# The token half moves outside the sum over tiles in the dense units of a two-layer encoder

## The chip, the cores and the metric

The kernel runs on one core of one Trainium2 chip, in one launch. The metric is the device time of that launch in microseconds, the median of several runs. The profile is that of one execution of the same program; its times count from the start of its span.

## The reference

One inference step of a two-layer hybrid encoder. 512 prompt tokens and 32 new tokens of another sequence go through the same weights, so the kernel treats them as 544 tokens of width 1024. All data are fp32. Each layer, cut to what matters here:

```
hn = rmsnorm(x)
parts = split(hn @ w_in)              # 23 column blocks: q, k, v, gates, ...
mix = concat(delta rule, window attention, latent attention, short conv)
x = x + mix @ w_out
x = x + square(relu(rmsnorm(x) @ mlp_w1)) @ mlp_w2      # 1024 -> 4096 -> 1024
x = x + (p @ ple_w_proj) * sigmoid(rmsnorm(x) @ ple_w_gate)
```

The result is the normed x and the new states and caches of both sequences.

## The kernel before

**Layout.** Activations lie feature-major: tile k of x holds features 128k to 128k + 127 on the partitions and 544 tokens along the free axis. `ha` (hidden_a) and `hb` (hidden_b) hold the two inputs of the dense products, eight tiles each, every tile as two fp32r halves: part 0 is the rounded value and part 1 what the rounding left.

**Dense units.** The weights come as 105 units per layer. A unit is one output tile: 128 output features, eight tiles of 128 x 128 weights, 512 KB. SyncE loads it into `raw` (two buffers), ScalarE rounds it to `whi` (w_high, L626), GpSimd writes the rest `wlo` (w_rest, L541), two buffers each. TensorE then sums over eight tiles k and three products (high x part 0, high x part 1, rest x part 0). One matmul takes at most half of the tokens, HALF = 272, so each sum is made twice, h = 0 and h = 1, in two banks of PSUM (`psum_p`): 8 x 3 x 2 = 48 matmuls for a unit. Two pairs of banks alternate between units. VectorE reads both banks of a finished unit with one instruction (L1154, L1161 and others), once `proj` has counted the unit's last matmul.

**Order on the engines.** It is written out by hand: each engine runs its own list in program order and waits for semaphores that the others raise. `product` (L1297) makes a unit in one piece; `unit_part` (L1314) makes it in PARTS = 4 pieces, between which the attention's small matmuls stand. `between` is a call that a product makes half way through, with small matmuls of other work.

**`ready`.** A stage's first unit does not wait for the whole of its input. It is given `ready(k)`, a wait on TensorE just before tile k is first used. These units have it: the first of a layer (L1508, for `normed`, VectorE's L896 on hidden_a); the first output projection (L1561, tiles in the order 6, 7, 4, 5, 2, 3, 0, 1, the last ones from L902 on hidden_b); the first of the MLP (L1567, for L896 again); the first over hidden_b of each of four MLP groups (L1573, for `hidden`: VectorE's L1161, L1163, L901 and L902 make one tile of hidden_b from one finished unit); and the first gate product (L1587). Behind the first unit of three of the stages, TensorE sums the squares for the norm (L1294, plain fp32).

**The MLP.** Four groups (GROUPS), each of eight units over hidden_a that give the eight tiles of hidden_b, then eight units over hidden_b that are added to x. The last tile of hidden_b is made from the unit that TensorE finishes just before it starts over hidden_b.

Of the kernel before, what the change touches and what calls it, by code (L numbers as in the profile page):

```python
# [24 lines left out]
P = 128  # L25
DEPTH = 2
D = 1024
KT = D // P
SEQ, DEC = 512, 32
TOK = SEQ + DEC  # L30
HALF = TOK // 2
# [27 lines left out]
RAW, SPLIT = 2, 2  # L59
# [116 lines left out]
PARTS = 4  # L176
# [34 lines left out]
def build(nc, w_units, w_kv, params, consts, x_t, p_t, conv_state, ckv_cache, kpe_cache, k_cache, v_cache,  # L211
          s_state, sconv_state, y_t, gdn_s_p, gdn_s_s, conv_p, conv_s, swa_k_p, swa_k_s, swa_v_p, swa_v_s,
          ckv_p, ckv_s, kpe_p, kpe_s, sconv_p, sconv_s):
    with ExitStack() as ctx:
# [7 lines left out]
        def place(name, shape, dtype=F32, at=None):  # L222
            size = 4
            for s in shape[1:]:
                size *= s
            offset = top[0] if at is None else at
            if at is None:
                top[0] += up32(size)
            ends.append(offset + size)
            return nc.alloc_sbuf_tensor_at(name, list(shape), dtype, offset=offset), offset  # L230

        x, _ = place("x", [P, KT, TOK])
        ha, a_at = place("hidden_a", [P, KT, 2, TOK], F32R)
        hb, b_at = place("hidden_b", [P, KT, 2, TOK], F32R)
        raw, _ = place("raw", [P, RAW, D])
        whi, _ = place("w_high", [P, SPLIT, D], F32R)
        wlo, _ = place("w_rest", [P, SPLIT, D], F32R)
# [65 lines left out]
        pp = ctx.enter_context(nc.psum_tensor("psum_p", [P, 4, 512], F32))  # L303
# [118 lines left out]
        def slot(o):  # L422

            return 0 if N_PRE <= o < N_IN else o % 2
# [11 lines left out]
        def mark(ins, sig):  # L436

            ins.then_inc(sig.sem, 1)
            sig.made += 1
# [847 lines left out]
        def _(pe):  # L1287
# [9 lines left out]
            def product(l, u, o, rhs, order, ready=None, g=0, between=None, cols=lambda k: slice(k * P, (k + 1) * P)):  # L1297

                b, s = slot(o), u % SPLIT
                pe.wait_ge(*lo_done.at(l, u + 1 + g * 2 * KT))  # L1300
                pe.wait_ge(*freed.at(l, (o - 1 if o > 1 else 0) + g * 2 * KT))
                for n, k in enumerate(order):
                    if between is not None and n == len(order) // 2:
                        between()
                    if ready is not None:
                        ready(k)
                    for z, (w, part) in enumerate(((whi, 0), (whi, 1), (wlo, 0))):
                        for h in range(2):
                            ins = pe.matmul(pp[:, 2 * b + h, 0:HALF], w[:, s, cols(k)],  # L1309
                                            rhs[:, k, part, h * HALF:(h + 1) * HALF],  # L1310
                                            start=(n == 0 and z == 0), stop=(n == len(order) - 1 and z == 2))
                mark(ins, proj)

            def unit_part(l, u, part):  # L1314

                if part == 0:
                    pe.wait_ge(*lo_done.at(l, u + 1))
                    pe.wait_ge(*freed.at(l, u))
                per = KT // PARTS
                for k in range(per * part, per * (part + 1)):  # L1320
                    for z, (w, half) in enumerate(((whi, 0), (whi, 1), (wlo, 0))):
                        for h in range(2):
                            ins = pe.matmul(pp[:, h, 0:HALF], w[:, u % SPLIT, k * P:(k + 1) * P],  # L1323
                                            ha[:, k, half, h * HALF:(h + 1) * HALF],
                                            start=(k == 0 and z == 0), stop=(k == KT - 1 and z == 2))
                if part == PARTS - 1:
                    mark(ins, proj)

# [171 lines left out]
            with pe.Fori(0, DEPTH) as l:  # L1500
                for u in range(N_PRE):
                    for item, *a in HOOKS[2 * u - 2] if u else []:

                        if item == "rope":
                            pe.wait_ge(*roped.at(l, a[0] + 1))
                        elif item == "c":
                            pe.wait_ge(*c_r.at(l, 1))
                    product(l, u, u, ha, range(KT), between=lambda: mid_unit(l, 2 * u),  # L1508
                            ready=(lambda k: pe.wait_ge(*normed.at(l, k + 1))) if u == 0 else None)
                    if u == 0:  # L1510
                        sum_x(l, 0)
                    mid_unit(l, 2 * u + 1)
# [5 lines left out]
                for j in range(4):  # L1518
                    half = j % 2 * (KEYS // 2)
                    mark(pe.matmul(pp[:, j, 0:KEYS // 2], wkv[:, 0, (j // 2) * P:(j // 2 + 1) * P],  # L1520
                                   ckv[:, half:half + KEYS // 2], start=True, stop=True), kproj)
                for j in range(4):
                    pe.wait_ge(*kcopied.at(l, j + 1))
                    for b in range(2 * j, min(2 * j + 2, 7)):
                        n = min(P, KEYS - b * P)
                        ins = pe.matmul(pp[0:n, j, (b % 2) * 256:(b % 2) * 256 + 256], ckv[:, b * P:b * P + n],
                                        wkv[:, 1, :], start=True, stop=True)
                    mark(ins, vproj)
                for j in range(3):
                    wait_apart(pe, v_raw.at(l, 1), vcopied.at(l, j + 1))  # L1530
                    for b in range(4 * j, min(4 * j + 4, 11)):
                        n = min(C, SWK - b * C)
                        ins = pe.transpose(pp[0:n, j, (b % 4) * P:(b % 4 + 1) * P], sv[:, b * C:b * C + n], ident)
# [5 lines left out]
                for item, n, *p in SCHEDULE:  # L1539
                    if item == "step":  # L1540
                        step(l, *LATER_STEPS[n])
                    elif item == "task":
                        if n < N_TASKS:
                            scores(l, n)
                        if 2 <= n < N_TASKS + 2:
                            turn_probs(l, n - 2)
                        if n >= 3:
                            sum_values(l, n - 3)
                    elif item == "part":
                        unit_part(l, n, *p)  # L1550
# [7 lines left out]
                ready = {6: mixed_d.at(l, 2), 4: mixed.at(l, NCH + SEQ // P + 1), 0: mixed_a.at(l, 1), 1: mixed_a.at(l, 2)}  # L1558
                pe.wait_ge(*orn.at(l, 2))
                for m in range(KT):  # L1560
                    product(l, U_OUT + m, U_OUT + m, hb, (6, 7, 4, 5, 2, 3, 0, 1),  # L1561
                            ready=(lambda k: pe.wait_ge(*ready[k]) if k in ready else None) if m == 0 else None)

                def mlp_group(g, g0):
                    for i in range(KT):
                        u = U_MLP + g0 * 2 * KT + i
                        product(l, u, u, ha, range(KT), g=g,  # L1567
                                ready=(lambda k: pe.wait_ge(*normed.at(l, KT + k + 1))) if i == 0 else None)
                        if g0 == 0 and i == 0 and isinstance(g, int):
                            sum_x(l, 1)  # L1570
                    for m in range(KT):
                        u = U_MLP + g0 * 2 * KT + KT + m
                        product(l, u, u, hb, range(KT), g=g,  # L1573
                                ready=(lambda k: pe.wait_ge(*hidden.at(l, g0 * KT + k + 1 + g * KT))) if m == 0 else None)
# [5 lines left out]
                for m in range(KT):  # L1580
                    if m % 4 == 0:
                        if m == 0:
                            pe.wait_ge(*ple_sp.at(l, 1))
                        for j in range(4):
# [3 lines left out]
                            ready=(lambda k: pe.wait_ge(*normed.at(l, 2 * KT + k + 1))) if m == 0 else None)  # L1588
# [3 lines left out]
            for h in range(2):  # L1592
                ins = pe.matmul(pt[:, h, 0:HALF], ones, sumx[:, h * HALF:(h + 1) * HALF], start=True, stop=True)
# [179 lines left out]
```

## Time and profile before

| | |
|---|---|
| median of 3 runs | 1735.46 us (1735.34 to 1738.63) |
| span of the profiled execution | 1734.8 us |
| TensorE busy (matmuls) | 1618.0 us, 93% |
| VectorE, GpSimd, ScalarE busy | 926.4, 643.4 and 498.0 us |
| mean granted clock of TensorE | 0.972 |
| L1309's largest group | 3520 matmuls over hidden_a and w_high |

The profile gives the profiled execution its span, from the first to the last instruction; what lies around it isn't recorded apart. PE is TensorE's matmuls, PEld its weight loads, which overlap them; DVE is VectorE, ACT ScalarE, POOL GpSimd, SP SyncE. Matmuls overlap each other in the array, so the length of one is longer than the distance between two.

### The profile page before, as it was taken

How to read it: one execution, taken by the hardware profiler on the slowest of the kernel's cores; microseconds unless marked ns; L12 is line 12 of the kernel's file. 1: busy time of each engine (PE TensorE's matmuls, PEld its weight loads, DVE VectorE, ACT ScalarE, POOL GpSimd, SP SyncE). 2: the span in 40 equal slices, each digit the busy share in tenths (PEclk: the TensorE clock that was granted, in tenths of full speed). 3: DMA queues.
4: the chain of work that ended last, by engine and by line, in shares of the span. 5: the costliest groups of instructions: out<-in, count | busy, mean ns of one | idle time of the engine just before them, and what ended most of it. 6: DMA issues, size and time to landing. Idle time of an engine off the chain costs nothing.

```text
span 1734.8 us, 36199 instructions
## 1 busy us (share of the span) xinstructions
PE 1618.0 (93%) x14582; PEld 1524.1 (88%) x14582; DVE 926.4 (53%) x1474; ACT 498.0 (29%) x838; POOL 643.4 (37%) x313
## 2 busy tenths in 40 slices
PE   4889999889999999999888999998999999999996
PEld 4879787679999999999877897866999999999995
DVE  4765476546527172564476655664473443617553
ACT  5422233433111111133254213334321111111332
POOL 2335121135434443455432441110544443444642
PEclk9999999989999999999988999998999999999998
DMA  4111011032232222222212110110322232222221
GB/s 171 62 50 39 26 38 52 1 78 86 89 90 90 86 85 85 94 87 75 91 62 61 38 39 26 38 39 6 110 86 86 86 94 89 85 85 85 91 80 64
DMA packets 43804, 122.46 MB, mean 71 GB/s; under 512 B 10960, under 2 KB 13776, under 8 KB 43536
## 3 DMA queue, kind: packets, MB, share of 16 engines
q1 hardware_dynamic: 43520, 118.74, 21.8%
q8 instruction: 96, 1.57, 0.4%
q10 hardware_dynamic: 144, 1.78, 0.3%
q14 instruction: 44, 0.36, 0.1%
HBM read 116.75 MB, written 3.76 MB: 69 GB/s over the span
## 4 chain that ended last, share of the span: by engine, by line
PE 55%; issue 31%; POOL 10%; ACT 2%; DVE 1%; DMA 0%; POOLq 0%; SPq 0%; ACTq 0%; DVEq 0%
PE psum_p L1309 54%; POOL w_rest L541 7%; POOL factor_t L571 2%; ACT hidden_a L645 1%; POOL inverse_t L566 0%; POOL x_squares_summed L553 0%; POOL inverse_t L564 0%; DMA x<-x_t 0%; ACT w_high L626 0%; DVE y L1282 0%; DVE ple_out L1267 0%; ACT x_squared L651 0%; DVE x L1260 0%; PE psum_t L1294 0%; SPq L455 0%
## 5 line engine op out<-in xcount | busy, mean ns | idle before, releaser
L541 POOL TENSOR_TENSOR w_rest<-raw,w_high 128x1024 fp32r<-128x1024 f32 x210 | 516.6, 2460 | 943.3 <-ACT w_high L626 943.2
L1309 PE MATMUL psum_p<-hidden_a,w_high 128*128 128x272 f32 x3520 | 603.3, 294 | 39.9 <-DVE hidden_a L896 33.9
L1309 PEld LDWEIGHTS psum_p<-hidden_a,w_high 128*128 128x128 f32 x3520 | 507.8, 191 | 45.0 <-DVE hidden_a L896 34.8
L626 ACT ACTIVATE w_high<-raw 128x1024 fp32r<-128x1024 f32 x210 | 222.4, 1059 | 832.8 <-PE psum_p L1309 783.3
L1309 PE MATMUL psum_p<-hidden_b,w_high 128*128 128x272 f32 x2560 | 430.5, 290 | 11.1 <-POOL w_rest L541 7.8
L1309 PEld LDWEIGHTS psum_p<-hidden_b,w_high 128*128 128x128 f32 x2560 | 365.0, 189 | 12.7 <-issue 12.7
L1309 PE MATMUL psum_p<-hidden_a,w_rest 128*128 128x272 f32 x1760 | 367.8, 290 | 0.0
L1309 PEld LDWEIGHTS psum_p<-hidden_a,w_rest 128*128 128x128 f32 x1760 | 279.6, 191 | 0.0
L1309 PE MATMUL psum_p<-hidden_b,w_rest 128*128 128x272 f32 x1280 | 265.5, 288 | 0.0
L1154 DVE TENSOR_TENSOR x<-psum_p,x 128x544 f32<-128x544 f32 x80 | 58.0, 724 | 292.0 <-PE psum_p L1309 289.6
L1309 PEld LDWEIGHTS psum_p<-hidden_b,w_rest 128*128 128x128 f32 x1280 | 201.2, 189 | 0.0
L901 DVE CAST hidden_b<-rope 128x544 fp32r<-128x544 f32 x64 | 157.2, 2457 | 2.2
L896 DVE SCALAR_TENSOR_TENSOR hidden_a<-x,parameters,hidden_a 128x544 fp32r<-128x544 f32 x48 | 96.9, 2042 | 50.1 <-ACT hidden_a L645 50.1
L1161 DVE SCALAR_TENSOR_TENSOR rope_in<-psum_p,rms 128x544 f32<-128x544 f32 x64 | 46.4, 725 | 104.0 <-PE psum_p L1309 101.0
L1323 PE MATMUL psum_p<-hidden_a,w_high 128*128 128x272 f32 x512 | 91.8, 301 | 0.0
L553 POOL TENSOR_TENSOR x_squares_summed<-x_squares_summed,x_squared 128x544 f32<-128x544 f32 x43 | 72.3, 1682 | 51.0 <-ACT x_squared L651 51.0
L1323 PEld LDWEIGHTS psum_p<-hidden_a,w_high 128*128 128x128 f32 x512 | 72.0, 189 | 8.9 <-issue 8.4
L713 ACT ACTIVATE probs<-psum_t,softmax_columns 128x192 f32<-128x192 f32 (+7 forms) x76 | 34.6, 455 | 72.2 <-DVE softmax_columns L1120 72.2
L1458 PEld LDWEIGHTS psum_p<-constants,probs 128*64 128x64 f32 (+4 forms) x200 | 19.6, 128 | 40.5 <-issue 38.4
L1323 PE MATMUL psum_p<-hidden_a,w_rest 128*128 128x272 f32 x256 | 53.1, 288 | 0.0
L1458 PE MATMUL psum_p<-constants,probs 128*64 128x128 f32 (+4 forms) x200 | 34.6, 275 | 17.8 <-ACT probs_t L727 14.6
L571 POOL TENSOR_TENSOR factor_t<-lower_t,constants 128x384 f32<-128x384 f32 x30 | 35.7, 1215 | 36.5 <-PE psum_t L1338 36.5
(252 smaller groups left out, 1594.0 us busy)
## 6 DMA issues: line engine op xcount, KB each, us to landing
raw<-w_units SPq DMA_DIRECT2D x210, 512.0 KB, 3.5
x<-x_t SPq DMA_DIRECT2D x8, 272.0 KB, 4.4
y_t<-y SPq DMA_DIRECT2D x8, 272.0 KB, 2.1
constants<-consts ACTq DMA_DIRECT2D x1, 1737.5 KB, 9.5
ple_in<-p_t SPq DMA_DIRECT2D x2, 544.0 KB, 7.3
w_kv<-w_kv SPq DMA_DIRECT2D x2, 256.0 KB, 4.6
ckv_p<-mla_c SPq DMA_DIRECT2D x2, 256.0 KB
mla_c<-ckv_cache SPq DMA_DIRECT2D x2, 128.0 KB, 4.2
```

The costliest lines, as they stand in the source:

```text
L541: mark(pool.tensor_tensor(wlo[:, u % SPLIT, :], raw[:, u % RAW, :], whi[:, u % SPLIT, :].bitcast(F32), ALU.subtract), lo_done)
L553: ins = pool.tensor_tensor(sumx[:], sumx[:], sqx[:, m % 2, :], ALU.add)
L571: mark(pool.tensor_tensor(factor_t[:, b, :].rearrange(jc, c=C), lt[:, b, :].rearrange(jc, c=C), mask, ALU.mult), bt)
L626: mark(act.activation(whi[:, u % SPLIT, :], raw[:, u % RAW, :], ACT.Copy), hi_done)
L713: mark(act.activation(prob[0:rows, t % 3, 0:keys], pt[0:rows, 2 + t % 2, 0:keys], ACT.Exp, bias=cols[:, 1:2], scale=SCALE_SWA if kind == " ...
L896: mark(dve.scalar_tensor_tensor(ha[:, m, 1, :], x[:, m, :], g, f(ha[:, m, 0, :]), ALU.mult, ALU.subtract), normed)
L901: step(dve.tensor_copy(dst(0), src), l)
L1154: link(dve, dve.tensor_tensor(two(x[:, m, :]), psum_of(o), two(x[:, m, :]), ALU.add), freed, l)
L1161: link(dve, dve.scalar_tensor_tensor(two(xr[:]), psum_of(o), 0.0, two(rms[:]), ALU.max, ALU.mult), freed, l)
L1309: ins = pe.matmul(pp[:, 2 * b + h, 0:HALF], w[:, s, cols(k)], rhs[:, k, part, h * HALF:(h + 1) * HALF], start=(n == 0 and z == 0), stop=(n ...
L1323: ins = pe.matmul(pp[:, h, 0:HALF], w[:, u % SPLIT, k * P:(k + 1) * P], ha[:, k, half, h * HALF:(h + 1) * HALF], start=(k == 0 and z == 0) ...
L1458: ins = pe.transpose(pp[0:n, 2, b * P:b * P + rows], prob[0:rows, t % 3, k0:k0 + n], ident[0:rows, 0:rows])
```

## The change

In `product` the loop over the halves becomes the outermost: all tiles and all three products for h = 0, then the same for h = 1. `between` is called ahead of h = 1, and `ready(k)` only in the pass for h = 0. In `unit_part` the first two of four pieces make h = 0, four tiles each, and the last two h = 1. The matmuls themselves, their operands, `start` and `stop`, the semaphore counts and the code of the other engines stay.

```
-                for n, k in enumerate(order):
-                    if between is not None and n == len(order) // 2:
+                for h in range(2):
+                    if between is not None and h:
                         between()
-                    if ready is not None:
-                        ready(k)
-                    for z, (w, part) in enumerate(((whi, 0), (whi, 1), (wlo, 0))):
-                        for h in range(2):
+                    for n, k in enumerate(order):
+                        if ready is not None and not h:
+                            ready(k)
+                        for z, (w, part) in enumerate(((whi, 0), (whi, 1), (wlo, 0))):
                             ins = pe.matmul(pp[:, 2 * b + h, 0:HALF], w[:, s, cols(k)],
                                             rhs[:, k, part, h * HALF:(h + 1) * HALF],
                                             start=(n == 0 and z == 0), stop=(n == len(order) - 1 and z == 2))
...
-                per = KT // PARTS
-                for k in range(per * part, per * (part + 1)):
+                h, per = 2 * part // PARTS, 2 * KT // PARTS
+                k0 = per * (part % (PARTS // 2))
+                for k in range(k0, k0 + per):
                     for z, (w, half) in enumerate(((whi, 0), (whi, 1), (wlo, 0))):
-                        for h in range(2):
-                            ins = pe.matmul(pp[:, h, 0:HALF], w[:, u % SPLIT, k * P:(k + 1) * P],
-                                            ha[:, k, half, h * HALF:(h + 1) * HALF],
-                                            start=(k == 0 and z == 0), stop=(k == KT - 1 and z == 2))
+                        ins = pe.matmul(pp[:, h, 0:HALF], w[:, u % SPLIT, k * P:(k + 1) * P],
+                                        ha[:, k, half, h * HALF:(h + 1) * HALF],
+                                        start=(k == 0 and z == 0), stop=(k == KT - 1 and z == 2))
```

## Rows read from the trace of the kernel before

**Rows 1.** Chain that ended last, in order of time: start us, us, what.

```profile
371.90 44.72 PE psum_p L1309 x336
416.61 0.92 PE psum_t L1294 x4
417.53 379.69 PE psum_p L1309 x3024
...
1268.42 379.69 PE psum_p L1309 x3024
```

**Rows 2.** Table of stretches: the long piece; then us, busy (instructions), PEclk, DMA.

```profile
417.53:797.22 379.69, 379.69 (x3026) 379.69 (x3026) 187.80 (x167) 75.60 (x79) 169.20 (x70) 1.00 0.28 87
```

**Rows 3.** Timeline, second MLP group's hand-over: start us, us, engine, line, [idle before <-releaser].

```profile
555.98 0.67 PE L1309 MATMUL psum_p<-hidden_b,w_high 128*128 128x272 f32 x4
...
556.17 0.72 DVE L1161 SCALAR_TENSOR_TENSOR rope_in<-psum_p,rms 128x544 f32<-128x544 f32 x1 [1.23 <-PE psum_p L1309]
...
557.70 2.52 DVE L901 CAST hidden_b<-rope 128x544 fp32r<-128x544 f32 x1
...
560.25 0.72 DVE L902 TENSOR_TENSOR hidden_b<-rope,hidden_b 128x544 fp32r<-128x544 f32 x1
```

**Rows 4.** Timeline, hand-over of the last MLP group, PE and DVE.

```profile
1599.72 0.67 PE L1309 MATMUL psum_p<-hidden_b,w_high 128*128 128x272 f32 x4
...
1604.00 0.72 DVE L902 TENSOR_TENSOR hidden_b<-rope,hidden_b 128x544 fp32r<-128x544 f32 x1
```

**Rows 5.** Timeline, first unit of layer one: its tiles, and what follows it.

```profile
19.64 10.90 DVE L896 SCALAR_TENSOR_TENSOR hidden_a<-x,parameters,hidden_a 128x544 fp32r<-128x544 f32 x8 [2.07 <-ACT hidden_a L645]
...
32.27 1.08 PE L1294 MATMUL psum_t<-x_squares_summed,constants 128*128 128x272 f32 x4
```

**Rows 6.** Timeline, first unit of layer two, PE and DVE.

```profile
878.48 3.95 DVE L896 SCALAR_TENSOR_TENSOR hidden_a<-x,parameters,hidden_a 128x544 fp32r<-128x544 f32 x4
...
880.10 1.11 PE L1309 MATMUL psum_p<-hidden_a,w_high 128*128 128x272 f32 x4
...
881.46 0.99 PE L1309 MATMUL psum_p<-hidden_a,w_high 128*128 128x272 f32 x4
...
884.80 1.08 PE L1294 MATMUL psum_t<-x_squares_summed,constants 128*128 128x272 f32 x4
```

**Rows 7.** Timeline, first unit of the MLP and its last tile.

```profile
410.42 0.67 PE L1309 MATMUL psum_p<-hidden_a,w_high 128*128 128x272 f32 x4
...
412.36 2.39 DVE L896 SCALAR_TENSOR_TENSOR hidden_a<-x,parameters,hidden_a 128x544 fp32r<-128x544 f32 x1 [1.01 <-ACT hidden_a L645]
```

**Rows 8.** Timeline, first output projection, its last tile, and the third.

```profile
354.49 0.74 PE L1309 MATMUL psum_p<-hidden_b,w_high 128*128 128x272 f32 x4 [1.68 <-ACT rope_in L829]
...
357.31 0.72 DVE L902 TENSOR_TENSOR hidden_b<-qkv,hidden_b 128x544 fp32r<-128x544 f32 x1
...
371.90 1.27 PE L1309 MATMUL psum_p<-hidden_b,w_high 128*128 128x272 f32 x4 [5.11 <-POOL w_rest L541]
```

**Rows 9.** Timeline, first gate product and its last tile.

```profile
798.97 2.38 DVE L896 SCALAR_TENSOR_TENSOR hidden_a<-x,parameters,hidden_a 128x544 fp32r<-128x544 f32 x1 [1.00 <-ACT hidden_a L645]
...
805.13 0.67 PE L1309 MATMUL psum_p<-hidden_a,w_high 128*128 128x272 f32 x4
```

**Rows 10.** Timeline of PE: first matmuls after three stops.

```profile
802.04 0.77 PE L1309 MATMUL psum_p<-ple_split,w_high 128*128 128x272 f32 x4 [1.84 <-DVE ple_out L1267]
...
851.31 1.16 PE L1309 MATMUL psum_p<-hidden_a,w_high 128*128 128x272 f32 x4 [2.14 <-POOL w_rest L541]
...
1652.93 0.76 PE L1309 MATMUL psum_p<-ple_split,w_high 128*128 128x272 f32 x4 [1.84 <-DVE ple_out L1267]
```

**Rows 11.** Table of stretches around and after those stops; columns as in rows 2.

```profile
851.46:854.87 3.41, 3.41 (x16) 3.41 (x17) 1.03 (x2) 0.66 (x1) 1.41 (x2) 0.50 0.00 0
1653.60:1657.01 3.41, 3.41 (x17) 3.41 (x16) 0.84 (x2) 0.00 (x0) 0.00 (x0) 0.50 0.31 123
...
803.67:807.08 3.41, 3.41 (x30) 3.41 (x29) 1.45 (x2) 1.06 (x1) 0.61 (x1) 1.00 0.06 25
```

## The prediction

> **What bounds the kernel now.** I read the chain of waits first. In each layer its longest piece is one unbroken run of dense matmuls on TensorE: 3024 in 379.69 us in the first layer and again in the second, after a piece of 336, the last six output projections and the first MLP unit [rows 1]. In the second layer the long one starts at 1268.42. 379.69 / 3024 = 0.1256 us for one matmul, unit ends included. The table of stretches for that piece shows PE and PEld busy for all of it, as many weight loads as matmuls, DVE busy half of the time, POOL 169 us, and a granted clock of 1.00 [rows 2]. So in the MLP only TensorE's pace and TensorE's stops count: any stop put there lengthens the kernel by itself.
>
> Then I read the timeline where one product hands over to the next, because the units that start a stage wait for their input tile by tile. The reader is to see how close those waits are now. In the second MLP group the first product over hidden_b starts at 555.98. The last tile it needs, hidden_b 7, comes from DVE: evacuation of the unit before from 556.17, a cast of 2.52 us at 557.70, a subtraction that ends at 560.25 + 0.72 = 560.97 [rows 3]. In the order of before tile 7 is touched after 7/8 of the unit, 42 matmuls: 555.98 + 42 x 0.1256 = 561.26. It is 0.3 us early, and TensorE doesn't stop.
>
> **The change part by part.**
>
> *Matmuls and weight loads.* Before and after there are 48 in a unit of 8 tiles, 12 in a unit of 2, with the same operands and, since each matmul has its own load now [rows 2], the same loads. The quarter units (unit_part) still issue 12 each, and the work called between the halves of a product still comes after 24 of 48. Nothing changes on another engine or on a DMA queue. What the trace of before doesn't show is the pace of fp32r matmuls that stay in one bank: all of them change bank at each step. Bounds: at the half clock six of them take 881.46 - 880.10 = 1.36 us, 0.2267 each, which halves to 0.1133 if pace went with the clock alone [rows 6]; that is the lower end. The upper end is the pace of the fp32 matmuls of L1294, whose two products over 272 columns, one in each of two banks, became four matmuls in 0.92 us, 0.23 each [rows 1]. The same row is the nearest to the question: of its steps one changes the bank and two stay in it, and both kinds together go at twice the half clock's halved pace, 2 x 0.1133 = 0.227, with 3 ns left for either. I therefore take 0.1256 as it is, a cost of 0, and keep -12 and +104 ns as the ends.
>
> *First product over hidden_b, four groups in two layers.* Now tile 7 is touched after 7/8 of the first half: 21 x 0.1256 = 2.64 us after the start. It is ready 560.97 - 555.98 = 4.99 us after it, plus 0.05 for the signal (a tile's arrival and the first matmul that waited for it stand that far apart). TensorE stops for 5.04 - 2.64 = 2.40 us, in h = 0, and the 3 + 24 matmuls left all stand behind that wait. The last group shows the same distances, 1599.72 and 1604.00 + 0.72 [rows 4]; tile 6 comes a whole unit earlier, so only tile 7 stops it. 8 x 2.4 = 19.2 us, with nothing beside it that could take it up [rows 2].
>
> *First product of the MLP.* It starts at 410.42; the last normed tile of hidden_a is ready at 412.36 + 2.39 = 414.75 [rows 7]. Before it was due at 410.42 + 5.27 = 415.69, after at 413.06: a stop of 414.80 - 413.06 = 1.74 us. Twice, 3.5 us.
>
> *First product of a layer.* It takes the tiles as DVE makes them, the last at 19.64 + 10.90 = 30.54; it ended at 32.27, where L1294 starts [rows 5]. With 6 matmuls per tile TensorE was itself the slower one; with 3 it keeps up, and 27 remain after the last tile: 30.59 + 27 x 0.1256 = 33.98, later by 1.7 us. In layer two 878.48 + 3.95 = 882.43 gives 885.87 against 884.80, 1.1 us [rows 6]. The reciprocal norm, the first evacuation and the second unit all stand behind it, so I pass on all of it: 2.8 us. If the clock rose too late for these 27, they would cost 0.2267 each, 2.7 us more per layer; with nothing passed on, 0.
>
> *First output projection.* Its last tile is ready at 357.31 + 0.72 = 358.03, due after the change at 354.49 + 2.64 = 357.13: a stop of 0.95 us. But TensorE stops two units later anyway, idle 5.11 us until 371.90 for a weight half whose transfer is late [rows 8], and that weight doesn't hang on this product. Cost 0; without that cover, 1 us a layer.
>
> *Gate product.* Its last tile is ready at 798.97 + 2.38 = 801.35, and the product starts only at 805.13 [rows 9]. Cost 0.
>
> *The clock.* The stops in the MLP are new, and the clock there is at its upper level now. What stops of that size do is in the rows: after an idle time of 1.84 us at 802.04 the grant stayed at 1.00; after 1.84 at 1652.93 and 2.14 at 851.31, which comes twice, once in each layer, it went to 0.50, 1.2 GHz [rows 10, 11]. In the stretch of 3.41 us at 0.50 some 16 matmuls start, where 3.41 / 0.1256 = 27 would: 11 x 0.1256 = 1.4 us lost. Counted as the profile counts idle time, from a matmul's own end (0.67 - 3 x 0.1256 = 0.29 us long [rows 3]), the new stop over hidden_b is 5.04 - 20 x 0.1256 - 0.29 = 2.2 us, as long as those that brought the clock down; the stop at the MLP's start is 1.6 us, shorter than all four. I take 6 falls of the 8: 8.4 us; bounds 0 and 10 falls, 14 us.
>
> Sum: 19.2 + 3.5 + 2.8 + 8.4 = 33.9 us on the profiled span of 1734.8 us, which makes 1768.7; around the span I leave the 0.7 us by which the median of the runs (1735.46) stands above it. **Forecast 1769.4 us**, 2% slower.
>
> **The rivals.**
>
> *A, the bank changes hold the pace down (faster).* If it is the change of bank at every matmul that keeps 0.1256 above 0.1133, the new order changes bank once in 24 and gains up to 12.3 ns on each of 2 x (3024 + 336) = 6720 matmuls on the chain [rows 1]: 83 us, and 1769 - 83 = 1686 us. It decides from 33.9 / 6720 = 5 ns on: below about 0.1205 us a matmul the new kernel isn't slower. For it: the pace is above what the half clock's pace halves to. Against it: the pace of L1294, and as many weight loads as matmuls, which can hold the pace by themselves. The Trainium skill, "TensorE: Matmul & The Clock Gate", section "A second HAM failure mode: psum-queue depth-cycling", tells of a kernel that cycled through PSUM banks at each iteration, where TensorE micro-idled and its clock swung; by that rule the new order would be the better one. This trace disagrees: the stretch that changes bank at every step has a clock of 1.00 and no idle time [rows 2]. The same page, "Back-to-back issue gap", gives N / 2.4 + 2.5 ns for one matmul alone, an estimate of 115.8 ns for 272 columns; were that reached, A would come to 1769 - 6720 x 0.0098 = 1703 us.
>
> *B, staying in a bank slows the pace.* Each accumulation follows at once on the one into the same columns. Each ns costs 6.7 us; 4 ns make 1769 + 27 = 1796 us. For it: no fp32r row excludes it. Against it: L1294 again, at half the rate of columns.
>
> *C, the tile comes sooner.* The cast of hidden_b takes 2.52 us beside POOL's subtraction; were it short, as DVE's other steps of 0.7 us, the stop over hidden_b would be 2.40 - 1.8 = 0.6 us, too short to touch the clock: 8 x 0.6 + 3.5 + 2.8 = 11 us, 1747 us. Against it: what starts POOL is the same end of a unit that starts DVE, and the change moves neither against the other.
>
> **How the numbers follow.** The forecast's mechanism has 0.80, A 0.10, B 0.06, C 0.04. Inside the first the falls of the clock (0 to 14 us), the start of the layer (0 to 8) and a pace off by 1 ns either way (7 us) spread it over about 1755 to 1785. The range of 1745 to 1790 adds C and half of B and leaves out A. About 0.2% (3.5 us) is what can be told from no change. Faster than that only in most of A: 0.09; within it, a small A or a layer of cancelling parts: 0.03; slower 0.88.
>
> **What would show it.** Right: eight waits of L1309 for DVE's subtraction L902 on hidden_b of about 2.4 us each, two of about 1.7 us for L896 at the start of the MLP, and the run of 3024 broken into pieces whose pace is 0.1256; the granted clock at 0.50 for a few us after most of the eight; the same wait for the late weight in the output projection, shorter by about 1 us. Wrong: an MLP that still runs unbroken, a pace in it that differs by over 1 ns, or waits that the next units give back.

## The result, and the profile after

The changed kernel takes **1761.3 us**, the median of 4 runs (1758.89 to 1763.42), against 1735.4 us for 4 runs of the kernel before beside them (1734.79 to 1738.63): 1.0145 times as long, 95% interval 1.013 to 1.0159. The profiled execution took 1763.42 us itself, with a span of 1761.5 us and a mean granted clock of 0.969; the span of before was 1734.8, so 26.7 us are to be found.

The chain of waits of after, from the third output projection of layer one to the end of its MLP, then pieces of layer two's MLP (start us, us, what); it answers to [rows 1]:

```profile
375.18 37.88 PE psum_p L1309 x288
...
414.82 2.37 DVE hidden_a L896
417.23 3.64 PE psum_p L1309 x27
...
421.79 42.08 PE psum_p L1309 x336
...
465.41 2.50 DVE hidden_b L901
...
468.72 95.38 PE psum_p L1309 x747
...
565.64 2.50 DVE hidden_b L901
...
568.95 93.84 PE psum_p L1309 x747
...
667.64 93.86 PE psum_p L1309 x747
...
766.35 45.74 PE psum_p L1309 x363
...
1284.82 42.08 PE psum_p L1309 x336
...
1331.75 95.36 PE psum_p L1309 x747
...
1530.66 95.23 PE psum_p L1309 x747
...
1630.74 45.75 PE psum_p L1309 x363
```

The unbroken piece of 3024 is gone. After each cast of hidden_b a piece of 747 begins: the 27 matmuls that were left behind the late tile (3 of tile 7 and the 24 of h = 1), and 15 units of 48. From 568.95 to 667.64 one group takes 98.69 us for 768 matmuls. In the kernel before 768 x 379.69 / 3024 = 96.43: this group lost 2.26 us. From 468.72 to 568.95 it is 100.23, which is 1.54 more; the groups of layer two that begin at 1331.75 and 1530.66 take 1.51 and 1.39 us more than 98.69. The table of stretches below says why. From the end of L1294, at 421.79, to the end of the MLP, layer one now takes 766.35 + 45.74 - 421.79 = 390.30 us and layer two 391.67, where both took 379.69: 10.6 and 12.0 us of the loss.

The hand-over to the second group, as a timeline of after (start us, us, engine, line, [idle before <-releaser]); it answers to [rows 3]:

```profile
564.12 0.73 DVE L1161 SCALAR_TENSOR_TENSOR rope_in<-psum_p,rms 128x544 f32<-128x544 f32 x1 [1.21 <-PE psum_p L1309]
...
565.64 2.49 DVE L901 CAST hidden_b<-rope 128x544 fp32r<-128x544 f32 x1
...
566.44 0.29 PE L1309 MATMUL psum_p<-hidden_b,w_rest 128*128 128x272 f32 x1
568.17 0.72 DVE L902 TENSOR_TENSOR hidden_b<-rope,hidden_b 128x544 fp32r<-128x544 f32 x1
...
568.95 0.52 PE L1309 MATMUL psum_p<-hidden_b,w_high 128*128 128x272 f32 x2 [2.22 <-DVE hidden_b L902]
...
569.30 0.28 PE L1309 MATMUL psum_p<-hidden_b,w_rest 128*128 128x272 f32 x1
```

DVE's chain is the old one and takes as long. TensorE has done its first seven tiles of h = 0 by 566.44 and starts nothing until 568.95: 2.51 us from one matmul's start to the next, where 0.125 is the rule, so 2.39 lost. Then 0.35 us, not 0.25, pass before the third matmul starts; 2.49 in all. The profile counts 2.22 of it as idle. All eight first products over hidden_b show the same 2.51.

The table of stretches of after: the MLP of layer one, 3.41 us right behind the stop of its first group and behind that of its second, 3.41 us behind a stop of 1.81 at the gated stage of each layer, and the start of layer two (stretch, us, PE, PEld, DVE, ACT and POOL busy with their instructions, granted clock, DMA share, GB/s); they answer to [rows 2, 11]:

```profile
420.88:797.22 376.34, 367.45 (x2911) 366.41 (x2911) 180.12 (x162) 71.92 (x73) 158.76 (x65) 1.00 0.27 84
...
468.86:472.27 3.41, 3.41 (x16) 3.41 (x17) 0.00 (x0) 0.00 (x0) 0.00 (x0) 0.50 0.46 144
...
569.00:572.41 3.41, 3.41 (x27) 3.41 (x28) 0.00 (x0) 0.00 (x0) 0.00 (x0) 1.00 0.40 148
...
816.99:820.40 3.41, 3.41 (x15) 3.41 (x16) 1.14 (x2) 0.00 (x0) 0.43 (x1) 0.50 0.42 144
1681.31:1684.72 3.41, 3.41 (x27) 3.41 (x28) 1.52 (x3) 0.07 (x1) 0.51 (x1) 1.00 0.42 154
...
885.28:902.35 17.07, 9.05 (x36) 8.41 (x37) 10.64 (x10) 10.23 (x13) 6.42 (x3) 0.50 0.19 63
```

A mean of 1.00 over the MLP hides what the short stretches show: behind the first stop the clock is at 0.50 and 16 matmuls start, behind the second at 1.00 and 27 do. Both stops are 2.22 us of idle time. Of the eight stops three are followed by a stretch at 0.50 (468.86, 1332.43, 1530.40), five are not. The two rows of the gated stage say the same with the layers exchanged: in the kernel before layer one kept its clock there and layer two lost it [rows 11], now it is the other way round.

### The profile page after: what moved, and what is told of

It reads as the page before. It is cut to its first block, busy times and chain, and to the rows that moved or that the text cites. A ratio compares the mean times of both kernels' runs of the same rounds, so it can differ in the third digit from the quotient of the medians.

```text
span 1761.5 us, 36199 instructions
## 1 busy us (share of the span) xinstructions
PE 1622.3 (92%) x14582; PEld 1525.3 (87%) x14582; DVE 925.6 (53%) x1474; ACT 497.8 (28%) x838; POOL 643.8 (37%) x313
## 4 chain that ended last, share of the span: by engine, by line
PE 53%; issue 31%; POOL 10%; DVE 4%; ACT 2%; DMA 1%; POOLq 0%; SPq 0%; DVEq 0%; ACTq 0%
PE psum_p L1309 52%; POOL w_rest L541 7%; POOL factor_t L571 2%; DVE hidden_b L901 1%; ACT hidden_a L645 1%; DMA constants<-consts 1%; POOL x_squares_summed L553 0%; POOL inverse_t L566 0%; ACT w_high L626 0%; POOL inverse_t L564 0%; DVE rope_in L1161 0%; DVE hidden_b L902 0%; DVE rope L1163 0%; DMA x<-x_t 0%; DVE y L1282 0%
## 5 line engine op out<-in xcount | busy, mean ns | idle before, releaser
L1309 PE MATMUL psum_p<-hidden_a,w_high 128*128 128x272 f32 x3520 | 682.8, 293 | 45.4 <-DVE hidden_a L896 39.4
L1309 PEld LDWEIGHTS psum_p<-hidden_a,w_high 128*128 128x128 f32 x3520 | 562.2, 192 | 51.5 <-DVE hidden_a L896 41.3
L1309 PE MATMUL psum_p<-hidden_b,w_high 128*128 128x272 f32 x2560 | 488.7, 290 | 27.8 <-DVE hidden_b L902 19.4
L1309 PE MATMUL psum_p<-hidden_a,w_rest 128*128 128x272 f32 x1760 | 512.9, 291 | 0.0
L1309 PEld LDWEIGHTS psum_p<-hidden_b,w_high 128*128 128x128 f32 x2560 | 406.1, 190 | 31.8 <-DVE hidden_b L902 21.6
L1309 PE MATMUL psum_p<-hidden_b,w_rest 128*128 128x272 f32 x1280 | 371.6, 290 | 0.0
L1309 PEld LDWEIGHTS psum_p<-hidden_a,w_rest 128*128 128x128 f32 x1760 | 337.3, 192 | 0.0
L1309 PEld LDWEIGHTS psum_p<-hidden_b,w_rest 128*128 128x128 f32 x1280 | 243.5, 190 | 0.0
L1323 PE MATMUL psum_p<-hidden_a,w_high 128*128 128x272 f32 x512 | 105.3, 302 | 0.0
L1323 PEld LDWEIGHTS psum_p<-hidden_a,w_high 128*128 128x128 f32 x512 | 80.1, 190 | 8.9 <-issue 8.4
L1323 PE MATMUL psum_p<-hidden_a,w_rest 128*128 128x272 f32 x256 | 73.9, 289 | 0.0
L1458 PE MATMUL psum_p<-constants,probs 128*64 128x128 f32 (+4 forms) x200 | 34.6, 275 | 17.8 <-ACT probs_t L727 14.7
```

Of the source, the lines that this page charges most:

```text
L1458: ins = pe.transpose(pp[0:n, 2, b * P:b * P + rows], prob[0:rows, t % 3, k0:k0 + n], ident[0:rows, 0:rows])
```

## The experiments

The theory W (waits): the loss is the wait for a late input tile in the units that have `ready`, above all the eight over hidden_b, plus what the clock takes after some of those stops. Its rivals put the loss, or a gain that hides in it, into the order in the banks itself.

**Old order in the units with `ready`, new order everywhere else.**

```
+                if ready is not None:
+                    ... (the loops of before: k, z, then h)
+                else:
                     ... (the loops of after: h, k, then z)
```

> Only the units that are given ready keep the order of before (halves innermost); all others have the new one. Theory W (the whole loss comes from the waits of the first units): their stops go, and what is left is the pace of the new order, 0.29 ns a matmul quicker in the trace of after, on some 6720 matmuls: 1735.4 - 1.9 = 1733.5 us. Rival O (the order in a bank costs in every unit): about 1759 us. Rival A in a small form (bank changes cost, and the new order saves more outside the MLP): below 1730 us.

Measured: 1734.11 us against 1736.17, ratio 0.9986 (0.9977 to 0.9995). The MLP of layer one is whole again, in the table of stretches of this kernel:

```profile
416.39:796.00 379.61, 379.61 (x3031) 379.61 (x3031) 188.45 (x168) 76.22 (x80) 169.38 (x70) 1.00 0.28 88
```

So what was lost sits in the units with `ready` alone. Most matmuls still run in the new order here, and in one and the same execution a unit's pieces come to 0.1253 us a matmul in the new order (336 in 42.09 us) and 0.1256 in the old (48 in 6.03 us): staying in a bank costs nothing, and the new order gives some 0.3 ns.

**The opposite: new order only in the units with `ready`.** The condition of the edit above is turned round (`if ready is None`), and the quarter units go back to the old order too.

> The mirror image: only the units that are given ready have the new order, all others and the quarter units that of before. Theory W: all of the loss stays and the 1.9 us of pace are not won: 1761.3 + 1.9 = 1763 us, with 8 waits of 2.4 us for L902. Rival O: 1737 us, as 12 of 150 units a layer and less are changed.

Measured: 1761.5 us, 1.0142 (1.0126 to 1.0157): the whole loss, with two stretches at 0.50 in the two MLPs where after has three. At the second hand-over, in this kernel's timeline (L1321 is the line of the matmuls in the new order):

```profile
570.25 0.51 PE L1321 MATMUL psum_p<-hidden_b,w_high 128*128 128x272 f32 x2 [2.23 <-DVE hidden_b L902]
```

**New order everywhere, but a first unit's last tile comes last for both halves.**

```
+                late = order[-1] if ready is not None else None
+                steps = [(h, n, k) for h in range(2) for n, k in enumerate(order) if k != late]
+                steps += [(h, len(order) - 1, late) for h in range(2) if late is not None]
```

> New order everywhere, but in the units that are given ready the last tile's six matmuls stand at the end: seven tiles for the first half, seven for the second, then tile 7 for both. Theory W: tile 7 is due after 42 matmuls again, as before the change, so the eight stops of 2.4 us and the two of 1.7 us go and the clock stays up in the MLP; the first unit of a layer still ends about 1.4 us late, as 27 matmuls follow its seventh tile: about 1736 us (1733 to 1738). Rival O (staying in a bank): about 1759 us.

Measured: 1735.37 us, 0.9998 (0.9989 to 1.0007). Its chain of waits has the long pieces back:

```profile
376.47 43.74 PE psum_p L1311 x336
...
421.13 378.54 PE psum_p L1311 x3024
```

42 matmuls now stand ahead of the last tile, as in the kernel before, and each half still runs 21 times in a row into its bank. The loss is gone, so it is the place of the late tile and not the order of the banks. 378.54 / 3024 = 0.1252 us is the quickest pace seen. The first unit of a layer, where several tiles are late and not only the last, still ends 1.8 and 2.6 us later than in the kernel before.

**The stop filled with work that nobody needs.** Ahead of the wait for tile 7, in the eight first products over hidden_b, 18 matmuls write to a free bank.

```
+                        if fill and not h and n == len(order) - 1:
+                            for _ in range(fill):
+                                pe.matmul(pt[:, 2, 0:HALF], whi[:, s, cols(0)], rhs[:, 0, 0, 0:HALF],
+                                          start=True, stop=True)
                         if ready is not None and not h:
```

> The new order, and in the eight first products over hidden_b 18 more matmuls (272 columns, into a bank that nothing reads) just ahead of the wait for tile 7; 18 x 0.1253 = 2.26 us of the stop of 2.40. Theory W with falls of the clock: the wait ends at the same time, nothing is later for it, and the three falls to 0.50 that the trace of after shows behind these stops go: 1761.3 - 3 x 1.4 = 1757 us, granted clock 1.00 from the MLP's second unit to its end. If the stops' length alone counts and the falls cost nothing: 1761 us. If the extra matmuls lie on the path: 1761 + 8 x 2.3 = 1779 us.

Measured: 1755.13 us, 1.0114 (1.0098 to 1.013). Its chain of waits around the first two hand-overs, where L1308 is the filler, and the table of stretches for both MLPs:

```profile
421.17 44.71 PE psum_p L1313 x357
465.88 2.26 PE psum_t L1308 x18
468.14 96.45 PE psum_p L1313 x768
564.59 2.26 PE psum_t L1308 x18
```

```profile
421.17:800.00 378.83, 378.83 (x3019) 377.98 (x3018) 182.17 (x164) 72.99 (x76) 161.86 (x67) 1.00 0.27 85
1280.00:1660.00 380.00, 380.00 (x3026) 379.10 (x3025) 183.05 (x164) 73.58 (x76) 162.72 (x67) 1.00 0.27 85
```

The tile is as late as ever, the fillers take the stop's time, and no stretch at 0.50 is left in either MLP. A piece of 768 takes 96.45. So some 6 us of the loss, by the two medians, were the clock: the three stretches in the MLP are 1.54 + 1.51 + 1.39 = 4.4 of it, and the rest lies outside the MLP, where the two executions lose the clock in different places.

**Only the eight first products over hidden_b in the new order, all else as before.** The product takes a flag, `late=m == 0`, that only the loop over hidden_b sets.

> Only the first product over hidden_b of each MLP group has the new order (4 of 105 units in a layer); all else is the kernel before. Theory W: eight stops of 2.4 us, 19.2 us, and 1.4 us for each stop behind which the clock falls (3 of 8 in the trace of after, none to 8 here): 1736 + 19 + 4 = 1759 us (1755 to 1766). If the starts of the MLP and of the layers carry as much as the forecast gave them: the same, since they are left out. If these eight are not the cause: 1736 us.

Measured: 1759.91 us, 1.0133 (1.011 to 1.0156). The interval is wide, because the runs of before beside it lay between 1732.3 and 1741.5. Eight stops of 2.51 us, two of them with the clock at 0.50 behind them. In its chain of waits a group without that, from 570.62 on, has 720 matmuls of the old order in 90.42 us, 0.1256 each:

```profile
566.98 3.64 PE psum_p L1321 x27
570.62 90.42 PE psum_p L1310 x720
```

By that ratio these eight units of 210 carry 23 of the 26 us (0.0133 x 1736); by the two medians side by side, 1759.91 and 1740.51, it is 19. The trace fits the former: 8 x 2.49 us and two stretches at 0.50 make 23.

**208 of 272 columns in the MLP's matmuls, in the old order and in the new.** `0:HALF` becomes `0:208` in both operands of the MLP's products, once on the kernel before and once on the changed one; one run each. The two theories of these runs are L (the weight loads set the pace) and S (the stream of columns does); the pair is there for rivals A and B.

> The kernel before, but the matmuls of the MLP's units take 208 of each half's 272 columns; the other 64 are left out of the sums. Theory L (the weight loads, one per matmul, set the pace, and so the bank order can't): the pace in the MLP stays at 0.125 us, the time near 1736 us. Theory S (streaming the columns sets it, plus a fixed cost of 0.012 us such as a change of bank): 0.1133 x 208 / 272 + 0.012 = 0.099 us, 6144 x 0.027 = 163 us less, about 1575 to 1600 us.

> The changed kernel with the same 208 columns in the MLP's units; the other 64 of each half are left out. Theory L: 0.125 us a matmul as with 272, about 1761 us. Theory S with a cost of the bank change: the pace is lower than that of the kernel before with 208 columns by up to 0.012 us.

Measured: 1658.04 us in the old order, 1693.12 in the new. The long pieces of the two chains of waits, old order first:

```profile
545.56 81.33 PE psum_p L1309 x726
```

```profile
647.37 83.68 PE psum_p L1309 x747
```

Both are 0.1120 us a matmul. Even where a matmul is shorter, the change of bank at each step costs nothing and staying in a bank gains nothing. L wanted 0.125 and S 0.099; the pace lies between, so neither alone sets it. What does stays open. Shorter units leave the tile less time in either order: at a hand-over TensorE is idle for 2.51 us in the new one instead of 2.22, and for 0.20 in the old one, which didn't stop before. So the stops set the two orders apart by about as much as at 272 columns. That the new kernel is 35 us longer here, and not 26, goes with the clock: in this run it is at 0.50 behind five of the eight stops, behind three of them for 6.83 us.

**Fillers at the stops that both kernels have.** On the kernel of the first experiment, plain fp32 matmuls into the free bank: 5 ahead of the third output projection, 4 ahead of the third projection of the gated stage, 4 ahead of the seventh gate product, 11 at the end of a layer.

```
+            def fill(n):
+                for _ in range(n):
+                    pe.matmul(pt[:, 2, 0:HALF], onesbd, cos64[:, 0:HALF], start=True, stop=True)
...
+                    if m == 6:
+                        fill(4)
                     product(l, U_PLE + 1 + m + m // 4, U_PLE + 4 * (m // 4 + 1) + m, ha, range(KT),
```

> The version with only the first units in the old order, and fp32 matmuls into a bank that nothing reads ahead of four known stops: 5 before the third output projection, 4 before the third projection of the gated stage, 4 before the seventh gate product, 11 at the end of a layer; each is two passes of 0.23 us and shorter in sum than its stop. If the falls of the clock cost what e4 showed: the falls after these stops go, about 1.4 us at each of three or four, 1.5 to 3 after the third output projection, 1 at the last sum: 1734 - 8 = 1726 us (1724 to 1730). If they cost nothing: 1734 us. If the fillers are on the path: over 1734 us.

Measured: 1726.76 us, 0.9934 (0.9916 to 0.9953), mean granted clock 0.980. The stretch behind the stop ahead of the seventh gate product, first in the kernel of the first experiment, then with the fillers; it is the second stop of [rows 10]:

```profile
850.62:854.03 3.41, 3.41 (x17) 3.41 (x16) 0.01 (x1) 0.66 (x1) 2.47 (x2) 0.50 0.00 0
```

```profile
850.72:854.13 3.41, 3.41 (x27) 3.41 (x28) 1.18 (x2) 0.66 (x1) 1.27 (x1) 1.00 0.00 0
```

It is faster than both kernels. Whether by the order or by the fillers, that run doesn't say, so the next two did: the same fillers on the kernel before, and the same kernel again beside it.

> The kernel before, its order untouched, with the same filler matmuls at the four places as in the last run. If the gain of that run came from the fillers alone, and the new order of the units that wait for nothing is worth what it measured by itself (0.14%, 2.4 us), this comes to 1726.8 + 2.4 = 1729 us, about 0.995 of the kernel before. If the order is worth nothing beside the fillers: 1727. If the fillers gain only together with the new order: 1735.

> The last kernel once more, beside the one above on the same chip, so that the two can be set against each other: 1727 us, 0.993 to 0.995 of the kernel before, and 2 us below the one above if its order is worth that.

Measured: 1726.43 us, 0.994 (0.9927 to 0.9954), without any of the change; 1726.52 us, 0.9935 (0.9922 to 0.9949), with it. The chain of waits of the former shows the old pace, 382.67 / 3048 = 0.1256, beside the 0.1253 of the latter's pieces:

```profile
415.91 382.67 PE psum_p L1309 x3048
```

So the gain is the fillers' alone. The 0.3 ns that the new order gives per matmul would be 2 us over the run; beside the fillers nothing of it is seen in the time.

## Why the prediction was right

The forecast of 1769.4 us had the direction, the mechanism and its places; it came out 8 us too long, 7 on the profiled span. Its terms against what the profile of after shows, in us on the span:

| term | forecast | measured |
|---|---|---|
| eight stops over hidden_b | 19.2 | 8 x 2.49 = 19.9 |
| clock behind the stops | 8.4 (6 of 8) | 1.54 + 1.51 + 1.39 = 4.4 |
| pace in the MLP | 0 | 6144 x -0.29 ns = -1.8 |
| stop at the MLP's start, twice | 3.5 | 3.6 |
| first unit of a layer | 2.8 | 2.1 + 2.7 = 4.8 |
| attention and output projection behind it | 0 | 0.3 - 4.5 = -4.2 |
| gated stage | 0 | 1.5 - 1.6 = -0.1 |
| sum | 33.9 | 26.6 |

The rows for whole stages are shifts: how much later an instruction at the stage's end starts in after than in before, less the same for one at its beginning. The span gives 26.7.

**The stops over hidden_b** are the eight waits that were forecast, for the subtraction L902, with 27 matmuls behind each. The page of after has them in the idle time of one of its costliest groups (line, engine, operation, count | busy us, mean ns | idle before, releaser):

```profile
L1309 PE MATMUL psum_p<-hidden_b,w_high 128*128 128x272 f32 x2560 | 488.7, 290 | 27.8 <-DVE hidden_b L902 19.4
```

Of these 19.4 us, 8 x 2.22 = 17.8 are the eight stops; the other 1.6 are the two output projections' own, of 0.86 and 0.77.

**The clock** behind the stops is the term of the sum that was mis-sized. I took from four stops of about 2 us, three of which were followed by 0.50, that 6 of 8 would be. It was 3 of 8 here and 2 of 8 in each of the two kernels that have the same stops, all of equal length, in one execution each. That term was too large by 4.0 us. What picks the stop is not seen in its length; the forecast's own bounds, 0 and 10 falls, were the honest statement. What one such stretch costs, 1.4 us by the forecast, was about right.

**The pace.** At 0.1253 us it is 0.3 ns below that of before, well inside the bounds of -12 and +104 ns, and near the 0 that I took from L1294. Rivals A and B both fall with it: A needed 5 ns, and at 208 columns the two orders agree to 0.1 ns. The Trainium skill's rule on cycling through banks ("TensorE: Matmul & The Clock Gate", "A second HAM failure mode: psum-queue depth-cycling") again finds no counterpart here: the clock is at 1.00 in the unbroken stretch of before [rows 2] and in that of the first experiment alike. The same page of the Trainium skill, in its section "Loop structure matters more than you think", draws the sum as the inner loop of an output tile as the good nest; the nest of after is of that form, and it is the slower one, by 2.49 us each, in the eight units whose input is still being made.

**Rival C** fell as well: the cast still takes 2.49 us.

**The MLP's start.** In the timeline of after, its first unit begins at 412.88; the tile is ready when DVE ends at 417.18, and TensorE follows at 417.23; it answers to [rows 7]:

```profile
412.88 0.41 PE L1309 MATMUL psum_p<-hidden_a,w_high 128*128 128x272 f32 x2
...
414.82 2.36 DVE L896 SCALAR_TENSOR_TENSOR hidden_a<-x,parameters,hidden_a 128x544 fp32r<-128x544 f32 x1 [1.01 <-ACT hidden_a L645]
...
417.23 0.52 PE L1309 MATMUL psum_p<-hidden_a,w_high 128*128 128x272 f32 x2 [1.55 <-DVE hidden_a L896]
```

**The first unit of a layer** cost 2 us more than its term, by the way that I had named as its bound. In the timeline of after for layer one and layer two; [rows 5, 6] are the same rows of before:

```profile
19.47 10.55 DVE L896 SCALAR_TENSOR_TENSOR hidden_a<-x,parameters,hidden_a 128x544 fp32r<-128x544 f32 x8 [2.07 <-ACT hidden_a L645]
...
34.39 1.08 PE L1294 MATMUL psum_t<-x_squares_summed,constants 128*128 128x272 f32 x4
...
890.61 8.21 DVE L896 SCALAR_TENSOR_TENSOR hidden_a<-x,parameters,hidden_a 128x544 fp32r<-128x544 f32 x7
...
903.91 1.08 PE L1294 MATMUL psum_t<-x_squares_summed,constants 128*128 128x272 f32 x4
```

In layer two the last tile is ready at 898.82, 16.39 us later than in the kernel before; L1294 follows at 903.91, 19.11 later; the difference of 2.7 belongs to the unit. With 3 matmuls per tile instead of 6 TensorE waits more while the tiles come, and its clock stays at 0.50 until 902.35, 3.5 us behind the last tile. In the kernel before the stretch at 0.50 ended at 882.19, 0.2 us ahead of the last tile, as the first row of its table of stretches says (columns as above; the other two rows are for the next paragraphs):

```profile
868.54:882.19 13.65, 6.70 (x28) 6.38 (x29) 10.25 (x8) 10.23 (x13) 6.45 (x3) 0.50 0.26 79
...
1145.01:1148.42 3.41, 3.41 (x12) 2.46 (x13) 2.41 (x9) 0.84 (x3) 0.00 (x0) 0.50 0.39 120
...
1223.50:1226.90 3.40, 3.36 (x15) 3.36 (x16) 2.58 (x3) 1.30 (x2) 3.40 (x3) 0.50 0.50 154
```

3.5 us at 0.2267 are some 15 of the 27 matmuls at the lower level, 15 x 0.1 = 1.5 us. The forecast gave the higher one to all of them. The five traces with the new order in this unit all have 17.07 us at 0.50 here, and the four with the old order that have no fillers at a layer's end 13.65; that the waiting is the reason is argued, not shown. Layer one is late in the same way: L1294 follows the last tile (19.47 + 10.55 = 30.02) by 4.37 us, where the forecast had 33.98 - 30.54 = 3.44. It is only 2.1 us later than in the kernel before because the tiles came 0.5 us sooner in this execution.

**The output projection** was rightly put at nothing. In the timeline of after, its own stop, and the late weight that takes it up in each layer; they answer to [rows 8]:

```profile
361.87 0.52 PE L1309 MATMUL psum_p<-hidden_b,w_high 128*128 128x272 f32 x2 [0.86 <-DVE hidden_b L902]
...
375.18 0.52 PE L1309 MATMUL psum_p<-hidden_b,w_high 128*128 128x272 f32 x2 [3.66 <-POOL w_rest L541]
...
1225.06 0.49 PE L1309 MATMUL psum_p<-hidden_b,w_high 128*128 128x272 f32 x2 [1.68 <-ACT rope_in L829]
...
1239.75 0.52 PE L1309 MATMUL psum_p<-hidden_b,w_high 128*128 128x272 f32 x2 [1.38 <-POOL w_rest L541]
```

The wait of 5.11 us became 3.66. In the kernel before, layer two's projection started, and its wait ended, as these rows of its timeline say:

```profile
1208.59 0.74 PE L1309 MATMUL psum_p<-hidden_b,w_high 128*128 128x272 f32 x4 [1.68 <-ACT rope_in L829]
...
1223.54 1.27 PE L1309 MATMUL psum_p<-hidden_b,w_high 128*128 128x272 f32 x4 [2.66 <-POOL w_rest L541]
```

Layer two's projection starts 16.5 us later than in the kernel before (1225.06 against 1208.59) and leaves the wait 16.2 us later (1239.75 against 1223.54): the weight takes up the new stop and 0.3 us more. In layer one it does the same: 3.7 us late at the projection's start, 3.3 behind the wait.

What I did not foresee is that layer two, which leaves its first unit 19.1 us late, has made good 2.6 us of that before the projection starts. In the traces this goes with the clock. From L1294 to the projection, leaving out the stretch just ahead of the projection that every trace has, the clock is at 0.50 for 13.65 us in the kernel before, with the stretch at 1145 in the middle row of the table above, which alone is worth 1.3 us, and for 10.24 us in after. The seven traces with 10.24 us pass this part 1.7 to 2.9 us faster than the kernel before; one more with 13.65 is 0.6 us faster; the three with 17.07 differ from it by 0.3 us at most. Behind the wait the kernel before loses another 1.5 us to its stretch at 1223.5 (the last row of that table), where after has none. In layer one it is the other way round up to the projection: after has 17.07 us at 0.50, before 10.24, and TensorE's lateness grows from 2.1 to 3.7 us.

So most of the -4.2 us in the table is the clock at places that have no stop of the change, and the forecast had no term for it. All five traces with the new order in layer two's first unit are among the seven with 10.24 us, but so are two kernels with fillers that have the old order there; whether the changed unit brings this about is open.

## What to carry to other kernels

Where a product starts on an input that is still being made, the place of the late tile in the order of the matmuls is its due time: moving the halves outside the sum halved it, and eight units of 210 then carried most of the loss. A change of loop order should be checked at the hand-overs between stages first, by comparing when each tile is made with when it is first touched; and units that wait can keep an order of their own, with the last tile's matmuls at the end. A stop of 2 us on TensorE costs more than itself when the clock falls behind it, so known stops are worth filling with idle matmuls: that alone made the kernel before faster by 0.6%.

## What the runs showed of the hardware

- Stops of equal length differ in what follows. Eight stops of 2.22 us of idle time brought the granted clock to 0.50, 1.2 GHz, three times in one execution and twice in each of two others; the stops of 1.81 to 1.84 us at the gated stage did so in layer two before the change and in layer one after it. Each of these stretches lasted 3.41 us, and in the MLP of after they cost 1.54, 1.51 and 1.39 us. Filled with matmuls, none of the eight did. With 208 columns the stops are of 2.51 us, and five of eight brought the clock down in the one run, three of them for 6.83 us.
- An fp32r matmul with its own weight load starts every 0.1253 us at 272 columns and every 0.1120 at 208: 0.21 ns for a column, half of 1 / 2.4 GHz = 0.417. The Trainium skill's "TensorE: Matmul & The Clock Gate", section "Back-to-back issue gap", says that in a stream of pairs the load and the matmul set the spacing together; these two points fit that in kind, with neither of them setting it alone.
- Twenty-four matmuls in a row into one bank run 0.3 to 0.4 ns quicker each than the same ones alternating between two banks, at the same clock and with as many loads. The order in which the weights and the input halves follow one another changes with the bank, so no run shows that the bank is the reason.
